# First attention of a two-block network: heads taken in two halves, half of the value projection spread over its steps, low halves of weights in quarters

**Profiler page.** One profiled execution on the slowest core, in us unless ns is written; L12 is line 12 of the kernel. 1 busy time (PEld: TensorE's weight loads), 2 busy tenths in 40 slices (PEclk: granted clock), 3 DMA queues, 4 the chain that ended last, 5 costly groups with the idle time before them and its releaser, 6 DMA issues.

```text
span 2203.8 us, 29293 instructions
## 1 busy us (share of the span) xinstructions
PE 1986.9 (90%) x10761; PEld 1425.3 (65%) x10762; DVE 676.3 (31%) x1112; ACT 584.7 (27%) x984; POOL 677.8 (31%) x382
## 2 busy tenths in 40 slices
PE   8997899999999999999999999998895997777784
PEld 7874688888888878888888776765684332222221
DVE  2348641111024225111002666544637000000002
ACT  2126423333212222333322232555421000000000
POOL 4422134444434452444444342332241011011100
PEclk9997999999999999999999999999897999999997
DMA  7311023332223342333323322220156899999996
GB/s 212 113 56 50 20 87 95 95 95 96 95 77 106 96 133 75 98 95 98 101 92 100 99 87 68 74 71 15 53 199 254 361 424 427 426 427 426 422 420 241
DMA packets 155408, 362.55 MB, mean 165 GB/s; under 512 B 16671, under 2 KB 88863, under 8 KB 130752
## 3 DMA queue, kind: packets, MB, share of 16 engines
q1 hardware_dynamic: 142880, 341.35, 42.0%
q10 hardware_dynamic: 7664, 11.71, 2.0%
q0 software_dynamic: 4784, 8.40, 1.0%
HBM read 355.64 MB, written 14.68 MB: 168 GB/s over the span
## 4 chain that ended last, share of the span: by engine, by line
PE 69%; DMA 16%; DVE 11%; issue 2%; POOL 1%; ACT 1%; SPq 0%; POOLq 0%; DVEq 0%; ACTq 0%
PE ps L1774 20%; PE ps L1776 19%; PE ps L1775 19%; DMA wpair<-l_expert 13%; PE ps L2298 5%; DMA xg<-x2d,nowi 2%; DVE hres L1170 1%; POOL wlo L1016 1%; DVE nmax L1250 1%; PE ps L2177 1%; DVE attn L1260 1%; DVE ratio L1257 1%; DVE hres L1165 1%; PE ps L2123 1%; PE ps L2196 1%
## 5 line engine op out<-in xcount | busy, mean ns | idle before, releaser
L1016 POOL TENSOR_TENSOR wlo<-wraw,whi 128x1024 fp32r<-128x1024 f32 (+2 forms) x244 | 573.0, 2353 | 914.9 <-ACT whi L651 914.4
L1774 PE MATMUL ps<-xhi,whi 128*128 128x512 f32 (+2 forms) x1196 | 461.8, 386 | 0.9 <-POOL wlo L1016 0.7
L1776 PE MATMUL ps<-xhi,wlo 128*128 128x512 f32 (+2 forms) x1196 | 459.1, 384 | 0.0
L1775 PE MATMUL ps<-xlo,whi 128*128 128x512 f32 (+2 forms) x1196 | 459.0, 384 | 0.0
L651 ACT CAST whi<-wraw 128x1024 fp32r<-128x1024 f32 (+2 forms) x244 | 245.9, 1014 | 607.4 <-PE ps L1776 571.8
L2298 PE MATMUL ps<-wpair,mx 128*32 128x512 f32 (+1 forms) x1920 | 226.3, 618 | 68.8 <-DMA wpair<-l_expert 67.5
L1774 PEld LDWEIGHTS ps<-xhi,whi 128*128 128x128 f32 x1196 | 225.4, 188 | 45.6 <-issue 3.4
L1776 PEld LDWEIGHTS ps<-xhi,wlo 128*128 128x128 f32 x1196 | 225.2, 188 | 43.9
L1775 PEld LDWEIGHTS ps<-xlo,whi 128*128 128x128 f32 x1196 | 225.2, 188 | 42.9
L2298 PEld LDWEIGHTS ps<-wpair,mx 128*32 128x32 f32 x1920 | 69.5, 113 | 224.3 <-issue 224.1
L1324 DVE TENSOR_TENSOR scr<-scr,ps 128x1024 f32<-128x1024 f32 x22 | 26.9, 1221 | 400.1 <-ACT scr L803 400.1
(11 more groups left out here) (383 smaller groups left out, 2354.8 us busy)
## 6 DMA issues: line engine op xcount, KB each, us to landing
wpair<-l_expert SPq DMA_DIRECT2D x180, 1024.0 KB, 26.1
wraw<-ffn_w_gate SPq DMA_DIRECT2D x88, 256.0 KB, 2.8
wraw<-ffn_w_up SPq DMA_DIRECT2D x88, 256.0 KB, 3.0
wraw<-ffn_w_down SPq DMA_DIRECT2D x44, 512.0 KB, 3.4
wraw<-w_in SPq DMA_DIRECT2D x36, 512.0 KB, 3.6
wraw<-attn_w_qkv SPq DMA_DIRECT2D x24, 512.0 KB, 9.0
wraw<-conv_w_in SPq DMA_DIRECT2D x96, 128.0 KB, 2.2
epair<-l_expert SPq DMA_DIRECT2D x12, 1024.0 KB, 17.0
```

Source lines behind the costliest of these rows:

```text
L1016: pool.tensor_tensor(l, wraw[:, s, :, 0:cols], h.bitcast(F32), ALU.subtract).then_inc(w_lo, 1)
L1774: pe.matmul(dst, ahi, bhi, start=start, stop=False)
L1775: pe.matmul(dst, ahi, blo, start=False, stop=False)
L1776: return pe.matmul(dst, alo, bhi, start=False, stop=stop)
```

**Timings so far.**

| what | value |
|---|---|
| median of 3 runs | 2208.96 us (2208.58 to 2212.13) |
| the profiled execution: its time, and the span of its trace | 2205.7 us, 2203.8 us |
| mean granted TensorE clock | 0.967 |
| busy: TensorE matmul / VectorE / ScalarE / GpSimd | 90% / 31% / 27% / 31% |
| chain that ended last: TensorE / DMA / VectorE / GpSimd / ScalarE | 69% / 16% / 11% / 1% / 1% |

**Task.**

```python
qkv = jnp.einsum('bsd,de->bse', x, w_qkv)          # 512 x 3072
...
def one_block(args):                               # 128 queries, 8 heads, two softmaxes each
    q_blk, bi = args
    s = jnp.einsum('bqhcd,bkhcd->bhcqk', q_blk, k).astype(f32)
    q_chunk = (bi * Q_BLOCK + jnp.arange(Q_BLOCK)) // CHUNK
    mask = key_chunk[None, :] <= q_chunk[:, None]
    s = jnp.where(mask, s, NEG_INF)
    p = jax.nn.softmax(s, axis=-1)
    a = p[:, :, 0] - lam * p[:, :, 1]
    return jnp.einsum('bhqk,bkhe->bqhe', a.astype(v.dtype), v)
...
o = rms_norm(o, g_sub) * (1.0 - lam_init)
return jnp.einsum('bse,ed->bsd', o.reshape(B, S, ATTN_WIDTH), w_o)
```

**Change tried.** The steps take heads 0 to 3 of all four blocks first, and then heads 4 to 7 (`FIRST`). The values of heads 4 to 7 are no longer a group of their own in four banks: their four token tiles pass one after the other through bank 5. Tile 0 is computed ahead of the scores, tile 1 between the scores of the first four steps, and tiles 2 and 3 in the first 16 steps, three matmuls in a step. ScalarE copies out the first three tiles, VectorE the fourth. Until step 16 all transpositions go to bank 4 (`turn_bank`). Splits that ScalarE makes in the steps come eight steps later. The normalisation of the first three blocks comes one step later. VectorE's one-element product `ratio` is written as a `tensor_scalar`. GpSimd makes a low half in four instructions of 256 columns in place of one of 1024 (in two where a pair has 384 columns a chunk).

```diff
--- before.py
+++ after.py
@@ -76,6 +76,15 @@
             steps.append([(g, (u + i) // 2, (u + i) % 2) for i in range(c)])
             u += c
     return steps
+
+
+FIRST = [(b, 4 * half + h) for half in range(2) for b in range(TILES) for h in range(4)]
+LATE = U1 // 2
+
+
+def turn_bank(u):
+
+    return 4 + u % 2 if u > LATE else 4
 
 
 STEPS = schedule()
@@ -357,6 +366,7 @@
         on_front = sem("on_front")
         on_pool = sem("on_pool")
         v_kept = sem("v_kept")
+        v_full = sem("v_full")
         orecip = sem("orecip")
         on_turned = sem("on_turned")
         oh_ready = sem("oh_ready")
@@ -708,8 +718,12 @@
 
             act.wait_ge(lam_prod, 1)
             act.activation(lams[:, 2:4], lams[:, 0:2], ACT.Exp).then_inc(lam_exp, 1)
+            def keep_values(t):
+                act.wait_ge(v_full, t + 1)
+                act.copy(vtok[:, t, BANKF:D], ps[:, 5, :]).then_inc(v_kept, 1)
+
             def exps(u):
-                nk = (u // HEADS + 1) * P
+                nk = (FIRST[u][0] + 1) * P
                 act.wait_ge(max_ready, u + 1)
                 if u >= 2:
                     act.wait_ge(a_ready, u - 1)
@@ -725,39 +739,41 @@
                                    ps[:, 2 * b + half, :].rearrange("p (c n) -> p c n", c=4),
                                    ACT.Identity, scale=gsub[:, 1:2]).then_inc(oh_ready, 1)
 
+            keep_values(0)
             for u in range(4):
                 exps(u)
-            act.wait_ge(w_used, 24)
-            act.copy(vtok[:, 2:4, BANKF:D], ps[:, 6:8, :]).then_inc(v_kept, 1)
+            keep_values(1)
             for k in range(U1 + 4):
+                if k == 8:
+                    keep_values(2)
                 if 4 <= k < U1:
                     exps(k)
-                if k in (4, 6, 8, 10):
+                if k in (12, 14, 16, 18):
                     split()
-                if k == 12:
+                if k == 20:
                     act.wait_ge(rope_done, 4)
                     act.wait_ge(rel_stored, 16)
                     split(dst=wo_hi[0])
-                if k == 14:
+                if k == 22:
                     split(dst=wo_hi[1])
-                if k == U1:
+                if k == U1 + 1:
                     act.wait_ge(oms_ready, 1)
                     act.activation(orstd[:, 0:3 * HEADS], oss[:, 0:3 * HEADS], ACT.Sqrt).then_inc(osd_ready, 1)
                 if 1 <= k <= U1:
                     u = k - 1
-                    nk = (u // HEADS + 1) * P
+                    nk = (FIRST[u][0] + 1) * P
                     act.wait_ge(a_turned, u + 1)
                     if u >= 2:
                         act.wait_ge(o_full, u - 1)
-                    act.copy(attnT[:, u % 2, 0:nk], ps[:, 4 + u % 2, 0:nk]).then_inc(at_ready, 1)
+                    act.copy(attnT[:, u % 2, 0:nk], ps[:, turn_bank(u), 0:nk]).then_inc(at_ready, 1)
                 if k >= 4:
                     u = k - 4
-                    b, h = divmod(u, HEADS)
+                    b, h = FIRST[u]
                     act.wait_ge(o_kept, u + 1)
                     if u:
                         act.wait_ge(o_sq, u)
                     act.activation(osq[:, :], otok[:, b, h * P:(h + 1) * P], ACT.Square,
-                                   accum_out=oss[:, u:u + 1]).then_inc(o_sq, 1)
+                                   accum_out=oss[:, b * HEADS + h:b * HEADS + h + 1]).then_inc(o_sq, 1)
             keep_turned_o(0)
             split(dst=wo_hi[2])
             split(dst=wo_hi[3])
@@ -1013,7 +1029,12 @@
                 s = lo.mod(RING)
                 pool.wait_ge(w_hi, lo.now + 1)
                 h, l = dst or (whi[:, s, :, 0:cols], wlo[:, s, :, 0:cols])
-                pool.tensor_tensor(l, wraw[:, s, :, 0:cols], h.bitcast(F32), ALU.subtract).then_inc(w_lo, 1)
+                part = cols // 2 if cols % 256 == 0 else cols
+                for a in range(2):
+                    for c in range(0, cols, part):
+                        at = slice(c, c + part)
+                        op = pool.tensor_tensor(l[:, a, at], wraw[:, s, a, at], h[:, a, at].bitcast(F32), ALU.subtract)
+                op.then_inc(w_lo, 1)
                 lo.add()
 
             def extra_splits(his, los):
@@ -1030,7 +1051,7 @@
             splits(6 * 4 + 4)
             extra_splits(wo_hi[0:2], wo_lo[0:2])
             pool.wait_ge(orecip, 1)
-            pool.wait_ge(o_kept, 3 * HEADS)
+            pool.wait_ge(o_kept, U1 - 4)
             pool.tensor_tensor(*scaled_o(0, 4, 8), ALU.mult).then_inc(on_pool, 1)
             for b in range(1, 3):
                 pool.tensor_tensor(*scaled_o(b, 0, 8), ALU.mult).then_inc(on_pool, 1)
@@ -1250,18 +1271,18 @@
                 run(dve.tensor_reduce(nmax[:, u % 2, :], ps[:, bk:bk + 2, 0:nk], AX_X, ALU.max, negate=True), mx)
 
             def mix(u):
-                nk = (u // HEADS + 1) * P
+                nk = (FIRST[u][0] + 1) * P
                 q = u % 2
                 dve.wait_ge(exp_done, 2 * u + 2)
                 run(dve.reciprocal(rl[:, u, :], lsum[:, q, :]))
-                run(dve.scalar_tensor_tensor(ratio[:, q:q + 1], lsum[:, q, 0:1], lams[:, 5:6], rl[:, u, 1:2], ALU.mult, ALU.mult))
+                run(dve.tensor_scalar(ratio[:, q:q + 1], lsum[:, q, 0:1], lams[:, 5:6], rl[:, u, 1:2], ALU.mult, ALU.mult))
                 if u >= 2:
                     dve.wait_ge(a_turned, u - 1)
                 run(dve.scalar_tensor_tensor(attn[:, q, 0:nk], prob[:, q, 1, 0:nk], ratio[:, q:q + 1],
                                              prob[:, q, 0, 0:nk], ALU.mult, ALU.add), ar)
 
             def keep_o(u):
-                b, h = divmod(u, HEADS)
+                b, h = FIRST[u]
                 dve.wait_ge(o_full, u + 1)
                 run(dve.tensor_scalar(otok[:, b, h * P:(h + 1) * P], ps[:, 6 + u % 2, 0:P], rl[:, u, 0:1], None, ALU.mult), ok)
 
@@ -1271,15 +1292,15 @@
                     mix(k - 1)
                 if k + 1 < U1:
                     peak(k + 1)
-                if k == 2:
+                if k == LATE + 1:
                     dve.wait_ge(w_used, used.add(DC // 2))
-                    run(dve.tensor_copy(vtok[:, 0:2, BANKF:D], ps[:, 4:6, :]), free)
+                    run(dve.tensor_copy(vtok[:, 3, BANKF:D], ps[:, 5, :]), free)
                 if k >= 3:
                     keep_o(k - 3)
-                if k == U1 - 1:
-                    dve.wait_ge(o_sq, 3 * HEADS)
+                if k == U1:
+                    dve.wait_ge(o_sq, U1 - 4)
                     run(dve.tensor_scalar(oss[:, 0:3 * HEADS], oss[:, 0:3 * HEADS], 1.0 / P, LN_EPS, ALU.mult, ALU.add), oms)
-                if k == U1:
+                if k == U1 + 1:
                     dve.wait_ge(osd_ready, 1)
                     run(dve.reciprocal(orstd[:, 0:3 * HEADS], orstd[:, 0:3 * HEADS]), Count(orecip))
                     run(dve.tensor_tensor(*scaled_o(0, 0, 4), ALU.mult), Count(on_front))
@@ -1981,37 +2002,62 @@
                                           qk[:, q % 2, t, c * P:(c + 1) * P], ident[:, :])
                 mm.then_inc(qk_turned, 1)
 
-            def first_scores(u):
-                if u == 0:
-                    pe.wait_ge(acc_free, 5)
-                if u in (0, 2):
-                    scores(u)
-                    scores(u + 1)
-
-            for g in range(6):
+            for g in range(5):
                 if g == 1:
                     pe.wait_ge(rel_kept, 1)
                 if g >= 2:
                     pe.wait_ge(acc_free, g - 1)
-                token_group(between=lambda u: turn_rotated(g - 1) if 1 <= g <= 4 and u == 1 else first_scores(u) if g == 5 else None)
+                token_group(between=lambda u: turn_rotated(g - 1) if g >= 1 and u == 1 else None)
                 free.add()
 
-            pe.wait_ge(acc_free, 6)
-            pe.wait_ge(v_kept, 1)
+            def late_values(t, u, parts=(0, 1)):
+                tok = slice(t * P, (t + 1) * P)
+                s = (pair.mod(RING) + u) % RING
+                if t == 0:
+                    pair_ready(u)
+                if u == 0 and parts[0] == 0:
+                    pe.wait_ge(v_kept, t) if t else pe.wait_ge(acc_free, 4)
+                for c in parts:
+                    k = 2 * u + c
+                    mm = three(ps[:, 5, :], xhi[:, k, tok], xlo[:, k, tok], whi[:, s, c, :], wlo[:, s, c, :], k == 0, k == DC - 1)
+                if t < 3 and u == 3 and c == 1:
+                    mm.then_inc(v_full, 1)
+                if t == 3 and c == 1:
+                    mm.then_inc(w_used, 1)
+
+            for u in range(4):
+                late_values(0, u)
+            pe.wait_ge(acc_free, 5)
+            scores(0)
+            scores(1)
+            late_values(1, 0)
+            late_values(1, 1)
+            scores(2)
+            late_values(1, 2)
+            scores(3)
+            late_values(1, 3)
+            free.add()
 
             def turn_probs(u):
                 pe.wait_ge(a_ready, u + 1)
```

(19 more changed lines are left out.)

**Outcome.** Change in run time: -0.87%.

The changed kernel takes 2190.24 us (median of 4 runs, 2187.96 to 2191.52) against 2208.77 us before: 18.5 us less, a ratio of 0.9913 with a 95% interval of 0.9896 to 0.9930. The profiled execution took 2190.2 us.

The account below looks back on a forecast made before the run. TensorE alone bounds the kernel until 154.5 us, then VectorE bounds the steps. The terms -11.3 + 2 + 1 - 4 - 0.5 give about -12.8 us, or 2196 us, between 2187 and 2206.

Parts of the forecast that it names:

- Matmuls out of the stretch ahead of the steps: Before the first attention's steps: 48 of 96 matmuls leave, 11.3 us less; three, 0.7 us, enter each of the first 16.
- the later normalisation: In the first attention: normalising the first three blocks one step later costs about 1 us more.
- the charge of 2 us: In the first attention's steps: 2 us more for steps in which TensorE, with the added matmuls, now ends last.
- The rival on the clock: First 16 steps: clock falls, TensorE bounds them, 1.4 us more each, 22 us, about 2214 us; chance of slower 0.08.
- VectorE beside GpSimd, in the first attention: In the 32 steps: the one-element ratio stalls 8 us beside GpSimd's subtractions; quarters give half back, 4 us.
- 0.5 us for all other stages: In the norm stages: similar stalls of VectorE beside GpSimd shorten, mostly off the path, 0.5 us less.

**Why the prediction was right, and which of its terms were mis-sized.**

The forecast was 2196 us, 12.8 us faster, within 2187 to 2206 us. The kernel took 2190.2 us, 18.5 us faster: the direction, the range and the mechanisms of its two large terms held, and the gain was under-sized by some 6 us, most of it in one small term.

**The main cause.** The gain has two parts. The new schedule (values spread over the steps, heads in halves, and the ratio's new form), with GpSimd's low halves left whole, made the kernel 9.5 us faster (2199.4 against 2208.9 us). The quarters alone, on the old schedule, made it 14.2 us faster (2194.6 us). Taking the quarters out of the whole change loses 9.2 us, taking the schedule out loses 4.4 us: the quarters, which I had as the smaller part, are the larger one. In the traces two stretches shrank: the first attention by 13.4 us (111.5 to 98.1 us from its first scores to its product with w_o), and the windowed attention of the last stage by 5.4 us (195.4 to 190.0 us from its first scores to its last).

**Matmuls out of the stretch ahead of the steps.** I counted 48 matmuls, 11.3 us, and gave back 1 us for the later normalisation and 2 us for steps in which TensorE would now end last. In the first attention's stretch of 111.5 us the schedule alone took 102.5 us. That is 9.0 us, where these terms sum to 8.3 (11.3 - 1 - 2). With 40 of the 48 matmuls left out of the steps, the stretch up to the end of the 16 steps took 2.0 us less and the product with w_o started 1.6 us earlier, although the 40 take 9.3 us: the charge of 2 us was about right, and TensorE's idle time in the VectorE-bound steps took the rest. (By the medians that run was 4.2 us faster, but the intervals of the two kernels overlap.)

**The rival on the clock.** It said that the clock would fall while TensorE held the additional matmuls, for 22 us more, about 2214 us (with 22 in place of the charge of 2 us, the forecast's own terms give about 2216 us). The clock was 1.00 in every 10 us stretch from 140 to 190 us. But my reason, that the additional work keeps it up, was wrong: with nearly all of that work left out it was 1.00 there as well. That the rival stayed away is luck, as far as my reason goes. In the old kernel the clock fell to 0.50, its lower level, soon after TensorE's 1.4 us stop before the transpositions, in the steps with 128 keys. Such a stop is not enough by itself: in the run with most of the additional matmuls left out, TensorE stopped for 1.48 us at the row below, and the clock was 1.00 from 180 to 190 us.

```profile
182.73 0.66 PE L2053 MATMUL ps<-ident,attn 128*128 128x128 f32 x4 [1.48 <-DVE attn L1281]
```

In the new kernel and in that run the clock fell after 190 us (0.83 and 0.64 between 190 and 200 us), in the steps with 128 keys of the second half of the heads. Why it did not fall in those of the first half stays open.

**VectorE beside GpSimd, in the first attention.** I expected half of 8 us back, 4 us. The quarters alone took 4.5 us off this stretch, and together with the schedule it fell by 13.4 us (9.0 + 4.5 is 13.5): here the two parts add up. VectorE's own time in the ratio and the mix of the two softmaxes fell by 3.6 us with the quarters, on the old schedule (33.0 to 29.4 us) and on the new one (31.3 to 27.7 us). Differences of about 1 us in the stretch are within what executions differ by: it took 110.4 us in the run with quarters beside the windowed attention alone, whose program is the old one in this stage. The mechanism is plain in the rows. The timeline of the kernel before:

```profile
165.83 2.34 POOL L1016 TENSOR_TENSOR wlo<-wraw,whi 128x1024 fp32r<-128x1024 f32 x1 [3.24 <-ACT whi L651]
...
166.28 1.91 DVE L1257 SCALAR_TENSOR_TENSOR ratio<-lsum,lams,rl 128x1 f32<-128x1 f32 x1
```

VectorE's one-element ratio began 0.45 us after GpSimd's subtraction, took 1.91 us, and ended when that ended; beside quarters the ratio and the mix waited 0.4 to 0.5 us each. The Trainium skill, in "SBUF — State Buffer", section "SBUF: two separate sides", states that VectorE and GpSimd share a pair of ports as an exclusive lock, held for a whole instruction, which bears on VectorE's instructions with two SBUF inputs or in a 2-port mode. The traces agree on the wait until the instruction's end (1.91 us for 0.23 us of work). I had not looked for the same wait elsewhere.

**The term that was wrong: 0.5 us for all other stages.** I read the norm stages only, and called their stalls off the path. The windowed attention of the last stage has the same pattern: GpSimd makes low halves (26 between 1290 and 1510 us) beside 32 steps of a block and a head, and VectorE scales each step's probabilities from SBUF to SBUF, for which TensorE's transposition waits. The timeline of the kernel before:

```profile
1452.06 2.35 POOL L1016 TENSOR_TENSOR wlo<-wraw,whi 128x1024 fp32r<-128x1024 f32 x1 [11.06 <-ACT whi L651]
1452.11 2.50 DVE L1490 TENSOR_SCALAR scr<-scr,rsum 128x384 f32<-128x384 f32 x1
...
1454.67 0.55 PE L2153 MATMUL ps<-ident,scr 128*128 128x128 f32 x3 [2.28 <-DVE scr L1490]
```

A scaling that takes 0.42 us when free takes 2.50 us beside a low half, and TensorE stands idle for 2.28 us behind it. With quarters beside this stage alone the kernel was 6.9 us faster by the medians (3 to 7 us by the interval), and the stage's scores took 188.3 in place of 195.4 us. In the trace of the changed kernel they took 190.0 us, 5.4 us less, where the forecast had 0.5 us for all other stages together. The whole change with whole low halves from the first feed-forward stage on took 2194.7 us, 4.5 us more than with quarters everywhere; this agrees, but does not prove the size, since its executions spread from 2191.3 to 2200.7 us, and in the profiled one only 2.2 us of the excess lay in the windowed scores. The row was in the profile: the scaling with 384 columns had a mean of 935 ns, more than twice its free 0.42 us, and the waits list had 7.1 us of TensorE on it.

**What stays open.** By the medians the two parts don't add up over the whole kernel: 9.5 + 14.2 is 23.7 us, the whole change gave 18.5. The intervals of the three are 2.6 to 3.8 us to either side, so it is not shown that they don't. In the traces part of the difference lies in the windowed attention, where the quarters took 7.1 us off the scores' stretch on the old schedule (195.4 to 188.3), but 3.8 us on the new one (193.8 to 190.0); why was not tested. Two places of the changed kernel's trace were slower, and neither was traced to a cause. Between the convolution's first gating on VectorE and the first windowed scores it took 611.8 us in place of 608.7. The first scores of the first attention came 2.2 us later; 1.6 us of that was also there in the run with quarters beside the windowed attention alone, whose program is the old one up to that point, so most of it is no effect of the change. The mean clock of the first 20 us was 0.91 in that run and in the changed kernel, and 1.00 in the profiled execution of the kernel before.

**What to carry to other kernels.**

Where a long GpSimd instruction runs beside a chain of short VectorE instructions, look in the rows for VectorE instructions with a mean far above their minimum, in every stage and not only where the change was aimed, and price those for which another engine waits. Cutting GpSimd's work into shorter instructions shortens each wait to the rest of one piece, at the price of more GpSimd time (four quarters took 2.8 to 4.2 us for some 2.35 us), which is free while nothing waits for it. Matmuls moved from a dense stretch into steps that another engine bounds can be nearly free where TensorE's share of the step leaves room for them: here 9.3 us of matmuls cost some 2 us.

**What the runs showed of the hardware that was not expected.**

- The one-element product as a tensor_scalar with two pointer scalars took 0.27 us beside a running GpSimd subtraction, and the same product as a scalar_tensor_tensor up to 1.91 us. It did not help by itself: with whole halves the next instruction with two SBUF inputs took the wait (1.40 in place of 0.75 us).
- A tensor_scalar on 384 columns from SBUF to SBUF does wait (2.50 in place of 0.42 us), while in the first attention the scaled copy from PSUM (128 columns) never did: its median was 351 ns and its longest 353 ns, before, with whole halves and with quarters.
- Between 160 and 180 us, in the attention's steps, the granted clock was 0.50 (1.2 GHz) in the old kernel and 1.00 (2.4 GHz) in the new one, with the matmuls that had moved there and with most of them left out; in both new programs it fell after 190 us instead.
